# Unnormed first products, unread meta columns and three moved pieces of work in a two-block transformer kernel

### Which function is being tuned?

```python
def rms_norm(x, g):
    y = xf * lax.rsqrt(jnp.mean(xf * xf, axis=-1, keepdims=True) + EPS)
    return (y * g.astype(jnp.float32)).astype(x.dtype)

def conv_gated_mlp(n, w_up, conv_w, w_down):        # conv over 3 tokens
    gate, up = jnp.split(n @ w_up, 2, axis=-1)
    gate = causal_dwconv(gate, conv_w)
    return (jax.nn.silu(gate) * up) @ w_down

def first_block(x, mem, ...):
    for i in range(DEPTH):                          # DEPTH = 2
        kvm = mem @ w_mem_kv[i]                     # memory keys and values of layer i
        ...                                         # attention, w_out
        x = layer_norm(DN_ALPHA * x + mix, ...)
        ffn = swiglu(x, ...) if i % 2 == 0 else moe_swiglu(x, ...)   # 8 experts, 2 for each token
        x = layer_norm(DN_ALPHA * x + ffn, ...)

def second_block(x, meta_tokens, ...):
    h = jnp.concatenate([meta, x], axis=1)
    for l in range(DEPTH):
        n = rms_norm(h, norm_mix[l])
        h = h + hybrid_mixer(n, ...)
        n = rms_norm(h, norm_ffn[l])
        h = h + conv_gated_mlp(n, w_up[l], conv_ffn[l], w_down[l])
    return h[:, N_META:]
```

### What does the change do?

In the second block, the first product behind each RMS norm (the mixer's first chunk, the MLP's unit 0) reads tiles that are multiplied by the norm's gain alone, and its result is multiplied by the root as it leaves PSUM; the normed tiles are made meanwhile for the products behind it. These first products go tile by tile, all output banks within one tile. In the second layer of the second block, work after attention covers 258 columns (the convolution reads two back) and, from the gated product on, 256. The router's logits go tile by tile, the token transposes and their split move ahead of the branch, the weight parts of the first three expert chunks are made before the branch (low parts on GpSimd), and the layer norm there no longer splits its tiles. The second layer's memory keys and values move into the first layer's attention.

```diff
+        plan_memory(0)
         for layer in range(2):
             if layer == 0:
                 ...
+                plan_memory(1)
...
-            return any(m <= c < m + 22 for m in mixer_at)
+            return moe_at <= c < moe_at + NH or any(m <= c < m + 22 for m in mixer_at)
...
+        from_token = [0, NM - 2]
+        from_out = [0, NM]
...
+                    if layer == 0 and i == 1:          # in attend, on TensorE, ScalarE and VectorE
+                        memory(1)
...
+            def early_unit(f, u, bk, g0, t0, t1):
+                ri = 2 * f - 3
+                for z in range(2):
+                    c, h, l = take(4, 512)
+                    for k in range(4):
+                        kk = 4 * z + k
+                        xh, xl = (nH, nL) if u else (uH, uL)
+                        pe.wait_ge(*rms.dve.at(("low" if u else "u low", ri, kk)))
+                        for i, bank in enumerate(bk):
+                            c_ = slice(128 * i, 128 * i + 128)
+                            s0 = g0 if i < 2 else t0
+                            ins = mm3(bank[:, 0:t1 - s0], h[:, k, c_], l[:, k, c_], xh[:, kk, s0:t1], xl[:, kk, s0:t1],
+                                      kk == 0, kk == KT - 1)
+                            ...
+                        if u == 0 and kk == 1:
+                            mean_squares(ri, range(KT))
+            def mean_squares(ri, tiles_k):
+                t0 = from_token[1] if ri == 3 else 0
+                bank = PB.take(pe, ("ms", ri), (rms.act, ("sd", ri))) if tiles_k[0] == 0 else PB.of(("ms", ri))
+                for k in tiles_k:
+                    pe.wait_ge(*rms.act.at(("square", ri, k)))
+                    ins = mm(bank[:, 0:T2 - t0], C("mean"), q3[:, k, t0:T2], k == 0, k == KT - 1)
+                    ...
...
+                    if u < 2 and steps is ffn and f >= 2:      # in ffn_in
+                        early_unit(f, u, bk, g0, t0, t1)
+                        continue
...
             def route():                               # TensorE
+                c, h, _ = take(KT, 8)
+                bk = [PB.take(pe, ("logits", i), (router.dve, ("logits", i))) for i in range(2)]
                 for k in range(KT):
                     pe.wait_ge(*ln.act.at(("x", 2, k)))
-                few_rows(8, hX, [A_, B_], router.pe, lambda i: ("logits", i), lambda i: (router.dve, ("logits", i)))
+                    for i, (t0, t1) in enumerate((A_, B_)):
+                        ins = mm(bk[i][:, 0:8], hX[:, k, t0:t1], h[:, k, :], k == 0, k == KT - 1)
+                        ...
+                for t, (t0, t1) in enumerate((A_, B_)):        # taken out of experts()
+                    for half in range(2):
+                        bank = PB.take(pe, ("x T", t, half), (moe.dve, ("x T", t, half)))
+                        for i in range(4):
+                            ins = tr(bank[:, 128 * i:128 * i + 128], hX[:, 4 * half + i, t0:t1], 128)
...
             def mixer(L):                              # TensorE
+                c, h, l = take(KT, 256)
+                bk = [PB.take(pe, ("bv", L, i), (pj.dve, ("bv", L, i))) for i in range(3)]
                 for k in range(KT):
-                    pe.wait_ge(*rms.dve.at(("low", 2 * L, k)))
-                rows(256, n_, tiles, pj.pe, lambda i: ("bv", L, i), lambda i: (pj.dve, ("bv", L, i)))
+                    pe.wait_ge(*rms.dve.at(("u low", 2 * L, k)))
+                    for i, (t0, _) in enumerate(tiles):
+                        ins = mm3(bk[i][:, 0:256], uH[:, k, t0:t0 + 128], uL[:, k, t0:t0 + 128], h[:, k, :], l[:, k, :],
+                                  k == 0, k == KT - 1)
+                    ...
+                    if L == 0:
+                        mean_squares(0, [k])
+                    elif k == 1:
+                        mean_squares(2, range(KT))
...
+                    before = c - NH if c >= NH and plan[c - NH][3] else c - 2 * NH     # ScalarE, high parts
+                    if before >= 0:
+                        act.wait_ge(*w_used.at(before))
...
             def route():                               # ScalarE
                 take()
+                turn.limit = moe_at + NH
+                turn.prepare(high)
+                for k in range(KT):
+                    act.wait_ge(*ln.act.at(("x", 2, k)))
+                    copy(r3[:, k, NM:T2], hX[:, k, NM:T2], scale=ALPHA).then_inc(*router.act.up(("residual", k)))
...
+            def unnormed(ri, k, h_ready):              # ScalarE
+                g, i = ("norm_mix", "norm_ffn")[ri % 2], ri // 2 * 8
+                t0 = from_token[1] if ri == 3 else 0
+                act.wait_ge(*h_ready)
+                copy(uH[:, k, t0:T2], hX[:, k, t0:T2], scale=C(g, i + k, 1)).then_inc(*rms.act.up(("u high", ri, k)))
+                f(q3[:, k, t0:T2], hX[:, k, t0:T2], ACT.Square).then_inc(*rms.act.up(("square", ri, k)))
...
+            turn.limit = moe_at + 2
+            turn.prepare(high)
+            layer_norm(2, split=False)
...
+                        if u == 0:                     # VectorE, conv_in
+                            tt(TM[:, 6 + g, 0:n], bank[:, 0:n], sd[:, g0:T2], ALU.mult).then_inc(*ffn.dve.up())
...
+            def u_low(ri, k):                          # VectorE
+                stt(uL[:, k, t0:T2], hX[:, k, t0:T2], C(g, i + k, 1), uH[:, k, t0:T2].bitcast(F32), ALU.mult,
+                    ALU.subtract).then_inc(*rms.dve.up(("u low", ri, k)))
...
+                    ts(vv[0:n, i, :], bank[:, 0:128], root, ALU.mult).then_inc(*pj.dve.up(("bv", L, i)))
...
+            for c in range(moe_at, moe_at + NH):       # GpSimd
+                low(c).then_inc(*w_low_pool.up(c))
```

More of the change, by code:

```diff
@@ L278, in plan_up, with plan_memory @@
                     laid(w[u, z])
-        for layer in range(2):
+        def plan_memory(layer):
             for c in range(2):
                 cols(a["w_mem_kv"][layer], 256 * c, 256 * c + 256)
+        plan_memory(0)
         for layer in range(2):
@@ L346, in go @@
             def go(self, c):
-                self.c = self.ahead = c
+                self.c, self.ahead = c, c + NH
         def flat_view(b, c):
@@ L541, in run, with memory @@
                     pass
[L543 to L548, removed]
+            def memory(layer):
+                run(product([0, 1], m_, 0, S, mem.pe, lambda key: ("mem k", layer, key),
+                            lambda key: (mem.act, ("k", layer, key)), lambda k: mem.dve.at(("low", k // 4 * 4))))
+                rows(256, m_, [(0, 128), (128, 256)], mem.pe, lambda i: ("mem v", layer, i),
+                     lambda i: (mem.dve, ("v", layer, i)))
             def swa_projections():
@@ L641, in layer_norm, with ffn_in @@
                 ins.then_inc(*ln.pe.up(("var", li)))
-            def ffn_in(f, steps, x_low, t0, t1):
-                n = t1 - t0
+            def early_unit(f, u, bk, g0, t0, t1):
[11 more added lines that the diff above has]
+                                      kk == 0, kk == KT - 1)
+                            if kk == KT - 1 and i < 3:
+                                ins.then_inc(*ffn.pe.up(("in", f, u, i)))
+                        if k == 3:
+                            ins.then_inc(*w_used.up(c))
+                        if u == 0 and kk == 1:
+                            mean_squares(ri, range(KT))
+                ffn.pe.same(("in", f, u, 3), w_used.at(c))
+            def mean_squares(ri, tiles_k):
[4 more added lines that the diff above has]
+                    ins = mm(bank[:, 0:T2 - t0], C("mean"), q3[:, k, t0:T2], k == 0, k == KT - 1)
+                    if k == KT - 1:
+                        ins.then_inc(*rms.pe.up(("ms", ri)))
+            def ffn_in(f, steps, x_low, g0, t0, t1):
                 for u in range(FT // 2):
@@ L708, in route @@
             def route():
+                c, h, _ = take(KT, 8)
+                bk = [PB.take(pe, ("logits", i), (router.dve, ("logits", i))) for i in range(2)]
                 for k in range(KT):
                     pe.wait_ge(*ln.act.at(("x", 2, k)))
-                few_rows(8, hX, [A_, B_], router.pe, lambda i: ("logits", i), lambda i: (router.dve, ("logits", i)))
+                    for i, (t0, t1) in enumerate((A_, B_)):
+                        ins = mm(bk[i][:, 0:8], hX[:, k, t0:t1], h[:, k, :], k == 0, k == KT - 1)
+                        if k == KT - 1 and i == 0:
+                            ins.then_inc(*router.pe.up(("logits", 0)))
+                ins.then_inc(*w_used.up(c))
+                router.pe.same(("logits", 1), w_used.at(c))
+                for t, (t0, t1) in enumerate((A_, B_)):
[3 more added lines that the diff above has]
+                            ins = tr(bank[:, 128 * i:128 * i + 128], hX[:, 4 * half + i, t0:t1], 128)
+                        ins.then_inc(*moe.pe.up(("x T", t, half)))
                 bank = PB.take(pe, "positions", (router.dve, "flag"))
@@ L849, in experts @@
                 spread_all(NE - 1)
```

(143 more changed lines are left out.)

156 lines of the change are left out of this document (80 added, 76 removed).

### What did one profiled run look like?

One profiled execution on the slowest core, in us unless ns is written; L12 is line 12 of the kernel. 1 busy time (PEld: TensorE's weight loads), 2 busy tenths in 40 slices (PEclk: granted clock), 3 DMA queues, 4 the chain that ended last, 5 costly groups with the idle time before them and its releaser, 6 DMA issues.

```text
span 2512.2 us, 35546 instructions
## 1 busy us (share of the span) xinstructions
PE 2312.1 (92%) x15008; PEld 2072.6 (83%) x15008; DVE 1672.2 (67%) x2250; ACT 1308.8 (52%) x1610; POOL 292.8 (12%) x240
## 2 busy tenths in 40 slices
PE   6789989859999999999998789898999789898999
PEld 6679979557888888888886679688999779788999
DVE  5655544548888898898897465745774465746773
ACT  4454444537777776776776543444443543444442
POOL 0100000200000000000002234330000433330000
PEclk9899999979999999999999889899999889999999
DMA  7225544128999999999997212234545212244544
GB/s 253 84 101 185 165 154 153 33 68 313 350 342 347 364 342 332 362 346 330 359 351 281 68 51 67 68 118 137 183 149 192 96 51 68 67 134 136 180 149 140
DMA packets 162374, 481.77 MB, mean 192 GB/s; under 512 B 8993, under 2 KB 102305, under 8 KB 130977
## 3 DMA queue, kind: packets, MB, share of 16 engines
q1 hardware_dynamic: 162208, 479.43, 54.7%
HBM read 478.35 MB, written 1.05 MB: 191 GB/s over the span
## 4 chain that ended last, share of the span: by engine, by line
PE 84%; DVE 9%; ACT 4%; issue 1%; POOL 1%; SPq 1%; DMA 0%; DVEq 0%; ACTq 0%; POOLq 0%
PE pb L474 82%; PE pb L482 2%; DVE rX L1808 1%; DVE TM L1814 1%; DVE W L1808 1%; DVE W L1799 1%; ACT wH L1251 1%; DVE rX L1799 1%; DVE sm L1941 0%; DVE sm L2557 0%; DVE nL L1799 0%; ACT hX L1248 0%; ACT mX L1248 0%; DVE TM L1799 0%; DVE mX L1799 0%
## 5 line engine op out<-in xcount | busy, mean ns | idle before, releaser
L1799 DVE TENSOR_TENSOR ringL<-ring,wH 128x2048 fp32r<-128x2048 f32 (+1 forms) x423 | 935.1, 2212 | 374.6 <-ACT wH L1251 374.3
L1251 ACT ACTIVATE wH<-ring 128x2048 fp32r<-128x2048 f32 (+1 forms) x467 | 866.1, 1857 | 470.9 <-PE pb L474 445.3
L474 PE MATMUL pb<-nH,wH 128*128 128x272 f32 (+1 forms) x2056 | 617.8, 300 | 29.3 <-DVE nL L1799 29.3
L474 PE MATMUL pb<-nH,ringL 128*128 128x272 f32 (+1 forms) x2056 | 599.2, 291 | 0.0
L474 PE MATMUL pb<-nL,wH 128*128 128x272 f32 (+1 forms) x2056 | 598.6, 291 | 0.0
L474 PEld LDWEIGHTS pb<-nH,wH 128*128 128x128 f32 x2056 | 400.1, 195 | 40.8 <-issue 38.6
L474 PEld LDWEIGHTS pb<-nL,wH 128*128 128x128 f32 x2056 | 399.5, 194 | 2.0
L474 PEld LDWEIGHTS pb<-nH,ringL 128*128 128x128 f32 x2056 | 399.7, 194 | 0.0
L2674 POOL TENSOR_TENSOR ringL<-ring,wH 128x512 fp32r<-128x512 f32 (+1 forms) x158 | 220.5, 1421 | 1433.8 <-ACT wH L1251 1433.8
L474 PE MATMUL pb<-wH,xgH 128*128 128x512 f32 x704 | 285.0, 405 | 4.8 <-DVE ringL L1799 4.8
L474 PE MATMUL pb<-wH,xgL 128*128 128x512 f32 x704 | 280.9, 399 | 0.0
(11 more groups left out here) (276 smaller groups left out, 3284.3 us busy)
## 6 DMA issues: line engine op xcount, KB each, us to landing
ring<-w_exp_in SPq DMA_DIRECT2D x176, 1024.0 KB, 4.9
ring<-w_exp_out SPq DMA_DIRECT2D x88, 1024.0 KB, 5.0
ring<-w_up SPq DMA_DIRECT2D x44, 1024.0 KB, 4.9
ring<-w_in SPq DMA_DIRECT2D x28, 1024.0 KB, 5.0
ring<-w_ffn_in SPq DMA_DIRECT2D x22, 1024.0 KB, 4.9
ring<-w_down SPq DMA_DIRECT2D x32, 704.0 KB, 4.1
ring<-w_out SPq DMA_DIRECT2D x16, 1024.0 KB, 5.3
ring<-w_gate SPq DMA_DIRECT2D x16, 1024.0 KB, 5.4
```

The lines of the kernel that those rows point to most:

```text
L474: return pe.e.matmul(out, lhsT, rhs, start=start, stop=stop, **kw)
L1251: return act.e.activation(out, x, ACT.Copy, **kw)
L1799: return dve.e.tensor_tensor(out, x, y, op)
```

### How fast was the old version?

| | before |
|---|---|
| median of three runs | 2516.53 us |
| profiled execution, own time | 2514.0 us |
| its span in the profile | 2512.2 us |
| mean granted TensorE clock | 0.958 |
| TensorE busy | 2312.1 us (92%) |
| VectorE busy | 1672.2 us (67%) |
| ScalarE busy | 1308.8 us (52%) |
| GpSimd busy | 292.8 us (12%) |
| chain that ended last: TensorE, VectorE, ScalarE | 84%, 9%, 4% |
| longest sum of TensorE's waits for one line: low parts of activations (VectorE) | 47.3 us in 8 waits |

### Did it help?

Change in run time: -1.2%.

The changed kernel takes 2488.76 us (median of four runs, 2485.28 to 2490.12) against 2517.01 us before: a ratio of 0.988, 95% interval 0.9866 to 0.9893. That is 28 us less. The profiled execution took 2489.15 us; its span is 2487.4 us.

The account below looks back on a forecast made before the run. TensorE was taken to bound the kernel, by gaps where a norm precedes a product and by columns elsewhere. Terms 8 + 16 + 18 + 15 + 4 = 61 us less gave 2455 us, 2432 to 2486 in 8 cases of 10.

Parts of the forecast that it names:

- Unnormed first products: Second block's MLPs and mixers: products on unscaled tiles fill the gaps ahead of the norms; 8 us and 16 us saved.
- unit 1's wait for PSUM banks: Both MLPs: unit 0 keeps four PSUM banks, the mean a fifth, unit 1 wants four of eight; 4.6 us given back.
- Unread columns: Second layer after its attention: dropping 14 to 16 of 272 columns saves 18 us.
- Router: At the router: logits by tile, transposes under the routing chain, no wait for first low weight parts; 15 us saved.
- Late memory keys: Memory keys move from the start (13.13 us) mostly into the first attention, where TensorE has holes; net 4 us saved.
- first way to a slower kernel: Early units stall for banks, ScalarE blocks norms, memory keys lengthen attention: 65 to 70 us, near 2523 us; slower 0.04.

### Why was the prediction wrong?

The forecast was 2455 us, 61 us less; measured were 2488.76 us, 28 us less. The direction held, the size was half. "Second block" below is the time from the last mean of the layer norm in front of that block, the mark, to the end, in one profile of each kernel. Term by term:

- Unnormed first products, forecast 8 us in the MLPs and 16 us in the mixers: this is the step that failed. For the MLPs the prediction took the gap ahead of the first product as saved, less 4.6 us for unit 1's wait for PSUM banks; for the mixers it let the next product start 9 us sooner and took that start as gained. The main cause of the shortfall is that the wait moved behind the first product: in the MLPs the 6.3 us without a matmul ahead of unit 0 became 8.1 and 8.3 us ahead of unit 1. With the norms and first products put back as before, and the rest of the change kept, the second block took 1123.6 us instead of 1130.7 (1129.2 in another profile of the changed kernel). By the medians that kernel was 1.8 to 6.8 us faster (2481.96 us against 2483.80 and 2488.76), within the scatter. So the term was worth between nothing and a loss of 7 us instead of a gain of 24. That is 24 to 31 of the 33 us that are missing.
- The reason in the MLPs is the fixed order of VectorE's queue. TensorE can go on only when two of unit 0's banks are read and unit 1's weights have their low parts, and VectorE came to both only behind the sixteen operations of the norm: norm to 1740.6 us, low parts to 1746.5, the two PSUM reads to 1748.6, first matmul of unit 1 at 1748.65. This was tested by order alone: with one weight part ahead of the norm and another behind the PSUM reads, the same instructions left waits of 2.2 and 2.3 us, and the second block fell by 14.5 us.
- In the mixers the next product did start sooner, but TensorE's next step in order, the product of the decays (the delta rule's factors), waits for columns that VectorE takes out of PSUM behind the norm and that two activations of ScalarE then turn. TensorE stood 3.8 us in the first mixer and 7.6 us in the second, where the kernel with the norms put back shows 0.15 and 0.25; about 4 of the 7.6 are the slow VectorE operation described at the end. The 84 pieces behind then took 13.8 and 14.2 us, instead of 10.9 and 10.7 with the norms put back. With that product two turns later the second block took 9.2 us less. The norm itself also came later, since its mean now stands among the matmuls of the first product: in the first mixer the reciprocal for its root starts 25.4 us from the mark (1382.11 - 1356.71), and 19.0 us with the norms put back (1371.83 - 1352.87). No run moved the mean alone, so its share is open.
- The cost at the lower clock was moved along with the wait. From 1749.0 to 1753.6 us, behind the gap, the granted clock is 0.50, the lower of its two levels, 1.2 GHz, and unit 1's matmuls take 0.43 us; ahead of the gap it is 1.00, and those of unit 0 took 0.29. In the kernel before, the slow stretch stood on unit 0, from 1748.30 to 1753.65, and it is as long on unit 1 now, from 1748.65 to 1754.00. The Trainium skill, "TensorE: Matmul & The Clock Gate", section "Part 1: The HAM clock gate", says that "the default state is throttled, and activity releases the throttle"; the trace agrees, by 0.43 us behind the gap and 0.29 us later on.
- Unread columns, forecast 18 us: 16.5 us in the second block, from the kernel with the norms put back against the kernel before. Right.
- Router, forecast 15 us: the first expert matmul came 14.6 us sooner, and took 0.48 us instead of 0.76. The gain past the experts, with the late memory keys in it, is 15.4 to 19.3 us over the six profiles of the changed kernel and its variants. Right.
- Late memory keys, forecast 4 us: TensorE began the projections 8.5 us sooner (35.19 against 43.66 us), and the first attention took that back; the MLP behind it starts 0.7 us sooner. The term was near nothing, 3 us of the miss.

That unit 1 would want banks that unit 0 still holds was in the prediction, with 4.6 us for two MLPs, and banks that stall the early units were its first way to a slower kernel. The stall was sized without the norm and the weight parts that stand ahead of those reads in VectorE's queue; it measured 16.4 us in the two MLPs.

### What carries over to other kernels?

When a product is started sooner by taking a norm off its path, the next question is what TensorE's second step needs, and at which place of each in-order queue that stands: weight parts and PSUM reads behind the norm made the old wait again here, one product later. The cure cost no instruction: with one weight part in an idle place ahead of the norm, the PSUM reads ahead of the second weight part, and the decays' product two turns later, the second block fell from 1130.7 to 1110.2 us. Work that was dropped outright, as the unread columns, came near its rows' price here: 18 us forecast, 16.5 measured.

### What did the runs show of the hardware?

In the second mixer a tiny VectorE operation, 128x12, takes 4.25 us, and the decays wait for it; the same operation takes 0.17 us in the first mixer and in both mixers of the kernel before. The timeline of the changed kernel, all engines but TensorE:

```profile
1954.46 4.50 POOL L2830 TENSOR_TENSOR ringL<-ring,wH 128x2048 fp32r<-128x2048 f32 x1 [13.29 <-ACT wH L1315]
1954.74 4.25 DVE L1896 TENSOR_TENSOR sm<-sm,pk 128x12 f32<-128x12 f32 x1
...
1959.02 0.46 ACT L1312 ACTIVATE sm<-sm 128x12 f32<-128x12 f32 x2 [3.01 <-DVE sm L1896]
1959.49 1.28 ACT L1312 ACT_TABLE_LOAD   x1
1960.79 0.21 ACT L1312 ACTIVATE sm<-sm 128x12 f32<-128x12 f32 x1
```

It starts 0.28 us into GpSimd's weight subtraction and ends 0.03 us behind its end (1958.99 and 1958.96). VectorE's operations on PSUM just ahead of it took 0.2 to 0.3 us each. In the four other profiles with unnormed first products the operation again stands beside that subtraction and takes 4.24 to 4.30 us; with the norms put back, GpSimd is idle there and it takes 0.17 us. The Trainium skill, "SBUF — State Buffer", section "SBUF: two separate sides", says that a VectorE operation with two SBUF inputs and a GpSimd operation that reads SBUF share a pair of ports as an exclusive lock: the one that starts first has it for its whole instruction. The trace agrees, by these 4.25 us. In the kernel before, GpSimd was through by then. No run moved that subtraction alone, so what the kernel would gain by it is open.

The six profiles that share the code ahead of the second block reach it between 1352.87 and 1356.71 us: 3.8 us of scatter with equal instructions, so a change of a few us is read from its own stage and not from the whole. The stage scatters too: the second block took 1130.7 and 1129.2 us in the two profiles of the changed kernel.
